# Giving GpSimd the low parts of two of every four split weight panels

**Profiler page.** The page is one execution under the profiler, slowest core; times in us unless marked ns, Lnnn a source line. Parts: engine busy times, 40 slices in busy tenths (PEclk is TensorE's granted clock), DMA queues, the critical chain, the costliest instruction groups (busy, mean ns, idle before and its releaser), DMA issues.

```text
span 1813.3 us, 33930 instructions
## 1 busy us (share of the span) xinstructions
PE 1644.6 (91%) x13644; PEld 1328.7 (73%) x13644; DVE 723.5 (40%) x1415; ACT 517.8 (29%) x838; POOL 110.1 (6%) x47
## 2 busy tenths in 40 slices
PE   7857899989989899989898897998899999999998
PEld 6746799989868899978786886777555555555554
DVE  1934788637535788422232521311411111111112
ACT  2123454443324555443124103300211111111111
POOL 0000112212101122210000000000000000000000
PEclk9958899999958999999999986999899999999999
DMA  6683455645556466547887441676699999999995
GB/s 220 180 217 98 116 167 166 199 129 149 150 147 186 142 183 185 186 70 115 125 116 109 71 47 23 80 135 172 235 395 393 393 395 395 395 394 394 393 394 230
DMA packets 372055, 375.72 MB, mean 207 GB/s; under 512 B 6800, under 2 KB 283536, under 8 KB 371728
## 3 DMA queue, kind: packets, MB, share of 16 engines
q1 hardware_dynamic: 371984, 374.69, 70.0%
HBM read 373.61 MB, written 1.05 MB: 207 GB/s over the span
## 4 chain that ended last, share of the span: by engine, by line
PE 58%; issue 20%; DMA 16%; ACT 2%; DVE 2%; SPq 1%; POOL 0%; POOLq 0%; DVEq 0%; ACTq 0%
DMA arena<-in_w_up 12%; PE lin L614 11%; PE mixp L1111 4%; PE mixp L1115 4%; PE lin L595 4%; PE lin L596 4%; PE lin L597 4%; DMA ring<-in_w_in 4%; PE stat L1137 2%; PE lin L865 2%; PE stat L1077 2%; PE lin L1091 1%; PE stat L595 1%; PE mixp L597 1%; PE mixp L596 1%
## 5 line engine op out<-in xcount | busy, mean ns | idle before, releaser
L595 PE MATMUL lin<-r_hi,w_hi 128*128 128x256 f32 x1024 | 303.2, 296 | 29.1 <-DVE r_lo L1513 16.9
L614 PE MATMUL lin<-h,ring 128*128 128x256 f32 x1280 | 295.6, 392 | 18.7 <-DMA ring<-in_w_in 15.7
L596 PE MATMUL lin<-r_lo,w_hi 128*128 128x256 f32 x1024 | 294.0, 287 | 0.0
L597 PE MATMUL lin<-r_hi,w_lo 128*128 128x256 f32 x1024 | 293.7, 287 | 0.0
L614 PEld LDWEIGHTS lin<-h,ring 128*128 128x128 f32 x1280 | 251.1, 198 | 57.5 <-DMA ring<-in_w_in 18.1
L595 PEld LDWEIGHTS lin<-r_hi,w_hi 128*128 128x128 f32 x1024 | 200.1, 195 | 37.1 <-issue 15.8
L596 PEld LDWEIGHTS lin<-r_lo,w_hi 128*128 128x128 f32 x1024 | 201.0, 196 | 0.7
L597 PEld LDWEIGHTS lin<-r_hi,w_lo 128*128 128x128 f32 x1024 | 200.8, 196 | 0.0
L1495 DVE TENSOR_TENSOR w_lo<-ring,w_hi 128x1024 fp32r<-128x1024 f32 x129 | 162.6, 1265 | 91.6 <-ACT w_hi L1185 69.9
L1111 PE MATMUL mixp<-arena 128*64 128x256 f32 x1024 | 157.0, 381 | 11.6 <-DMA arena<-in_w_up 11.6
L1115 PE MATMUL mixp<-arena 128*64 128x256 f32 x1024 | 156.3, 379 | 0.0
(11 more groups left out here) (360 smaller groups left out, 2270.9 us busy)
## 6 DMA issues: line engine op xcount, KB each, us to landing
arena<-in_w_gate SPq DMA_DIRECT2D x32, 2048.0 KB, 19.0
arena<-in_w_up SPq DMA_DIRECT2D x32, 2048.0 KB, 22.1
arena<-in_w_down SPq DMA_DIRECT2D x32, 2048.0 KB, 19.4
ring<-in_ffn_w_up SPq DMA_DIRECT2D x88, 512.0 KB, 4.0
ring<-in_w_in SPq DMA_DIRECT2D x64, 512.0 KB, 9.1
ring<-in_w_ada SPq DMA_DIRECT2D x48, 512.0 KB, 5.5
ring<-in_ffn_w_down SPq DMA_DIRECT2D x44, 512.0 KB, 3.4
ring<-in_odd_w_qkv SPq DMA_DIRECT2D x24, 512.0 KB, 3.8
```

The costliest lines, as they stand in the source:

```text
L595: pe.matmul(o, w_hi[:, slot, c], r[0], start=start, stop=False, skip_group_check=True)
L596: pe.matmul(o, w_hi[:, slot, c], r[1], start=False, stop=False, skip_group_check=True)
L597: return pe.matmul(o, w_lo[:, slot, c], r[0], start=False, stop=stop, skip_group_check=True)
L614: mm = pe.matmul(lin[b][:, 0:T], w[:, i, :], rhs[:, i, :], start=i == 0, stop=i == k - 1)
```

**Starting point.**

| what | value |
|---|---|
| median of 3 runs | 1815.19 us (1812.95 to 1823.94) |
| span of the profiled execution | 1813.3 us |
| TensorE matmuls, busy | 1644.6 us (91%) |
| VectorE, busy | 723.5 us (40%) |
| of it, low parts (129 of them, mean 1265 ns) | 162.6 us |
| ScalarE, busy | 517.8 us (29%) |
| GpSimd, busy | 110.1 us (6%) |
| of it, low parts (43 of them, mean 2556 ns) | 109.9 us |
| mean granted TensorE clock | 0.933 of full speed |

**Reference program.**

```python
def conv_ffn(x, norm_g, w_up, conv_w, conv_b, w_down):
    h = rms_norm(x, norm_g)
    u = causal_dwconv(h @ w_up, conv_w, conv_b)      # 3 taps, w_up is 1024 x 5632
    gate, val = jnp.split(u, 2, axis=-1)
    return x + (jax.nn.silu(gate) * val) @ w_down    # w_down is 2816 x 1024
```

**Patch.** GpSimd makes the low part of slots 1 and 3, VectorE that of slots 0 and 2. The waits for the low part follow: slots 1 and 3 are counted on GpSimd's semaphore. GpSimd's loop takes two panels a turn, and what is left over comes behind it.

```diff
-POOL_SLOT = 3
+POOL_SLOTS = (1, 3)
...
         def wait_split(eng, n, it=None):
 
-            slots = (POOL_SLOT,) if n % RING == POOL_SLOT else [s for s in range(RING) if s != POOL_SLOT]
-            event = w_split_pool if n % RING == POOL_SLOT else w_split
+            slots = POOL_SLOTS if n % RING in POOL_SLOTS else [s for s in range(RING) if s not in POOL_SLOTS]
+            event = w_split_pool if n % RING in POOL_SLOTS else w_split
             v = lower_parts(n, slots) + 1
             eng.wait_ge(event, v if it is None else it * len(slots) + v)
...
         @block.gpsimd
         def _(pool):
+            def split_lo(n, it=None):
+
+                v = splits_before(n) + 1
+                pool.wait_ge(w_hi_ready, v if it is None else it * RING + v)
+                pool.tensor_tensor(w_lo[:, n % RING, :], ring[:, n % RING, :], w_hi[:, n % RING, :].bitcast(F32),
+                                   ALU.subtract).then_inc(w_split_pool, 1)
+
             for first, end in ((OUT0, ADA1), (OUT1, BLOCK2)):
-                first += (POOL_SLOT - first) % RING
-                with pool.Fori(0, (end - first + RING - 1) // RING) as it:
-
-                    pool.wait_ge(w_hi_ready, it * RING + (splits_before(first) + 1))
-                    pool.tensor_tensor(w_lo[:, POOL_SLOT, :], ring[:, POOL_SLOT, :], w_hi[:, POOL_SLOT, :].bitcast(F32),
-                                       ALU.subtract).then_inc(w_split_pool, 1)
+                mine = [n for n in range(first, end) if n % RING in POOL_SLOTS]
+                turns = len(mine) // 2
+                with pool.Fori(0, turns) as it:
+                    split_lo(mine[0], it)
+                    split_lo(mine[1], it)
+                for n in mine[2 * turns:]:
+                    split_lo(n)
...
             def split_lo_loop(n, it=None):
 
-                if n % RING == POOL_SLOT:
+                if n % RING in POOL_SLOTS:
                     return
```

**Estimate beforehand.** The prediction took a ring of GpSimd, VectorE and ScalarE to bound both up-projections: +2 and +12.6 us, +3 at two starts, perhaps 1 back, about +16. It forecast 1831 us, 8 times in 10 between 1820 and 1840.

**Outcome.** Run time went up by 0.70%.

The kernel after takes 1827.26 us (median of 17 runs, 1817.43 to 1831.96), the kernel before in the same comparison 1813.02 us (17 runs, 1805.22 to 1823.94). The ratio is 1.0070, 95% interval 1.0051 to 1.0089: slower by 9 to 16 us. The profiled execution of after has a span of 1822.8 us, 9.5 us more than that of before. TensorE's mean granted clock was 0.937 of full speed in it, 0.933 before, so the loss isn't the clock's.

What follows compares the result with a forecast made beforehand.

Steps and rivals of the forecast that it cites:

- both up-projections would run at this ring: Feed-forward up-projections: with GpSimd on second and last panel, both get the ring, about 12.77 us a turn, not TensorE's 11.51.
- the length of the ring: Up-projection turn after the change: cast end moves from 271.04 to 271.23, so the ring becomes about 12.77 us.
- the added subtraction: Second GpSimd subtraction in an up-projection turn: starts 0.09 us after 268.33, runs 2.66, then a cast tail of 0.15.
- The first up-projection, forecast at +2 us: First feed-forward up-projection: 9 turns, each 0.2 us longer, +2 us.
- the second, forecast at +12.6 us: Second feed-forward up-projection: 10 turns going from 11.51 to 12.77 us, +12.6 us.
- The starts of the QKV product and of the second up-projection: At each of these two starts, 1.5 us of held casts on TensorE's path, +3 us together.
- the list of places: Both up-projections and two starts lose time; down projections, QKV panels and output products stay at TensorE's pace.
- give 1 us back: Elsewhere in the kernel: VectorE work shed there returns perhaps 1 us.
- a sum of 16 us: Whole kernel: all terms together about +16 us, with later stages shifting by the whole of it.
- The rival named in the forecast: First up-projection: casts slip between GpSimd's subtractions, turns reach 11.51 us, kernel about 1806 us; no separate chance given.

**Why the prediction was right, and where it was off.**

The main cause: a GpSimd subtraction makes casts, bias additions and two-input operations of VectorE stand still until it ends, and the one added to each turn closed a ring of VectorE, ScalarE and GpSimd in the second up-projection that is slower than TensorE. The ring runs so: GpSimd's subtraction holds a VectorE cast, the convolution taps behind the cast come late, ScalarE's silu waits for them and its copy of the next panel's high part comes behind the silu, and GpSimd's next subtraction needs that high part. With GpSimd subtractions on scratch data added to the kernel before, for which nobody waits, the kernel lost 34 us. With GpSimd's second panel taken away again from the second layer's output product and feed-forward part, that feed-forward stage went from 214.0 to 204.1 us and the kernel from 1827 to 1816 us.

That both up-projections would run at this ring, and not at TensorE's 11.51 us, held: the turns went from 12.58 to 12.51 us in the first and from 11.51 to 12.52 us in the second. The waits of the second one show the change of master. Before, ScalarE waits there for TensorE; after, it waits for VectorE. The rows give who waited for whom, us in total, times and the longest, first from 625 to 725 us of before, then from 625 to 740 us of after:

```profile
ACT ub L1223 <- PE lin L597: 40.7, 35, 1.4
```

```profile
ACT sgf L1238 <- DVE ub L1584: 51.9, 19, 3.7
...
PE lin L595 <- POOL w_lo L1465: 3.5, 6, 0.7
```

TensorE meets the ring at GpSimd's low part: once it has used up its lead, it stands once a turn until the low part of the turn's second panel is done. From 679.01 to 679.95 us, for one, no matmul starts, where otherwise one starts every 0.12 us; the profile calls 0.66 us of this idle. That is nearly the whole 1.0 us that a turn grew. But GpSimd made the low part of this panel before as well, in 2.5 us, and TensorE didn't wait for it over that stretch. What makes it late now is the ring: the subtraction starts only when ScalarE's high part is there. The turns also grew, to 13.13 us, when the added GpSimd subtractions were on scratch data.

One term was mis-sized, the length of the ring. The prediction took 2.66 us for the added subtraction; it takes 2.41. In the measured turn the second panel's subtraction, with no multiply beside its start, takes 2.41 us, and the last one, which starts 0.02 us after a VectorE multiply of 0.42 us has started, takes 2.67. The forecast had copied the second kind. So the ring is 12.52 us and not 12.77. The first up-projection, forecast at +2 us, came out 1.0 us shorter as a stage, and the second, forecast at +12.6 us, cost 10.1 us in ten turns (12.52 - 11.51 each). So these two terms, 14.6 us in the forecast, were some 5 us too high.

The starts of the QKV product and of the second up-projection, forecast at +3 us, cost about 4: TensorE has a new wait of 2.14 us at the first, and one of 1.96 us, before 0.30, at the second. The forecast named casts as the operation to be held; it was the product of input, gain and norm factor, 2.57 us instead of 0.47.

The step that failed is the list of places. The forecast named the up-projections and two starts and let the rest stay as it was, or give 1 us back, which no stage shows apart from its scatter. In the first mixer GpSimd now has two panels, both just when VectorE adds the norm's bias, and TensorE's wait grew from 5.25 to 9.43 us. When GpSimd was made to begin after these additions, the wait was 5.26 us again and the stage 4.2 us shorter. The 4.2 us missed and the ring sized too long nearly cancel. It is by this luck that a sum of 16 us stood so near the 14 measured by the medians (9 to 16 by the ratio's interval).

The rival named in the forecast, that the casts slip in between the subtractions and the first up-projection too runs at TensorE's pace, didn't occur: all 44 casts were lengthened, the shortest to 0.71 us. What it would have been worth is shown by leaving out slot 1's low parts in the kernel before, with nothing given to GpSimd: the first up-projection did reach 11.5 us a turn, but the kernel gained only 1 to 9 us. The relief of VectorE was worth little, because only the first up-projection was slower than TensorE's 11.5 us; the second stayed at 11.52.

The hold itself is what the Trainium skill, "SBUF — State Buffer", section "Who interferes with whom", states: a VectorE instruction with two inputs in SBUF (the on-chip memory), or in a two-port mode, and a GpSimd instruction that reads SBUF exclude each other, and the second one to issue fully blocks. The trace agrees: the product of input, gain and norm factor, with two SBUF inputs, took 2.57 us instead of 0.47 beside GpSimd, and the convolution tap that takes one of its two inputs from PSUM (the memory that TensorE writes to) stayed at 0.48 us. The casts and the additions of the bias, with one SBUF input, were held as well; whether they ran in a two-port mode no run here shows.

**What to carry to other kernels.**

An engine that is 6% busy isn't free: before work is moved to it, ask which operations of its neighbour stand still meanwhile, and whether one of them lies in a ring with the moved work. Two copies of a loop that differ only in which turn position the second engine has are a measurement already made: in the kernel before, 12.58 us with GpSimd last in the turn and 11.51 us with it second. Then look at every place where the moved work will run, the first one above all, not only at the loops.

**What the runs showed of the hardware.**

The exclusion works both ways. In the QKV product VectorE's low part began 0.05 us ahead of GpSimd's; GpSimd's then lasted 3.44 us instead of 2.40, and the VectorE operation behind, otherwise 0.43 us, took 2.63:

```profile
429.15 1.22 DVE L1503 TENSOR_TENSOR w_lo<-ring,w_hi 128x1024 fp32r<-128x1024 f32 x1
429.20 3.44 POOL L1465 TENSOR_TENSOR w_lo<-ring,w_hi 128x1024 fp32r<-128x1024 f32 x1 [4.27 <-ACT w_hi L1179]
430.29 2.63 DVE L1693 TENSOR_TENSOR mixers<-mixers,cst 128x256 f32<-128x256 f32 x1
```

With slot 1's low part left out, the multiply of one turn began at the same moment as GpSimd's subtraction, 247.28 us, and took 0.43 us; one turn later, at 258.80, it began 0.02 us behind it and took 2.67 us. In the first of these turns GpSimd took 2.69 us instead of 2.41 and the cast behind the multiply was held, 2.26 us; in the second GpSimd took 2.41 us and the cast 0.29. So 0.02 us in the order of two starts decide which VectorE operation is held and whether GpSimd loses 0.3 us; VectorE loses some 2 us either way. The turns of that kernel swing between 11.4 and 11.8 us.
